# A projection in eight column blocks a tile, with attention heads turned in pairs

## The diff under test

The 16 gate columns lie in `w_in` just ahead of the attention's columns in the weights' layout in SBUF, so that the blocks become eight: 512 columns (16 gates and the first 496 of queries and keys), 272, and six of 512. VectorE reads the gates from the first block. Rotated heads h and h + 4 are put side by side, so that one transpose turns both: heads 0 to 3 land on partitions 0 to 63, heads 4 to 7 on 64 to 127, and the two key heads in the same way. The six turned groups become five. Keys, cached keys and queries in the attention keep this layout, and scores read the half of the partitions that belongs to the head's key group. The SyncE loop over the tiles' stores is written out.

```diff
@@ -73,6 +73,12 @@
+def group_rows(h):
+
+    kv = h // (AH // AKV)
+    return slice(kv * AD, (kv + 1) * AD)
...
+GA = IN_W
...
-        qat = room(6 * D, AH * P, AD)
+        qat = room(6 * D, 4 * P)
...
-        ZB = [(A0, 512, "d"), (A0 + 512, 256, "d"), (S0, 512, "a"), (U0, 512, "a"), (Q0, 512, "d"),
-              (K0, 512, "a"), (V0, 512, "d"), (O0, 512, "a"), (G0, 16, "d")]
+        ZB = [(GA, 512, "d"), (GA + 512, 272, "d"), (S0, 512, "a"), (U0, 512, "a"), (Q0, 512, "d"),
+              (K0, 512, "a"), (V0, 512, "d"), (O0, 512, "a")]
         NZ = len(ZB)
-        NT = 6
+        NT = 5
+        last_on_bank = [max(j for j in range(NZ) if j % 3 == b) for b in range(3)]
         per = {"d": sum(b[2] == "d" for b in ZB), "a": sum(b[2] == "a" for b in ZB)}
         rank = [sum(c[2] == b[2] for c in ZB[:j + 1]) for j, b in enumerate(ZB)]
         zsem = {"d": z_dve, "a": z_act}
 
         def weights(k, c0, n):
 
-            if U0 <= c0 < A0:
+            if c0 >= GA:
+                return keep.big[:, k, G0 + c0 - GA:G0 + c0 - GA + n]
+            if c0 >= U0:
                 return keep.w_us[:, k, c0 - U0:c0 - U0 + n]
-            at = c0 if c0 < U0 else c0 - A0 + U0
-            return keep.big[:, k, at:at + n]
+            return keep.big[:, k, c0:c0 + n]
 
         @block.sync
...
-                sp.wait_ge(t_out, t * NT + 2)
+                sp.wait_ge(t_out, t * NT + 1)
                 sp.dma_start(row(T["qat"], t), qat[:]).then_inc(st_qa, 16)
+                sp.wait_ge(t_out, t * NT + 4)
+                sp.dma_start(row(T["qkt"], t), qkt[:]).then_inc(st_qk, 16)
                 sp.wait_ge(t_out, t * NT + 5)
-                sp.dma_start(row(T["qkt"], t), qkt[:]).then_inc(st_qk, 16)
-                sp.wait_ge(t_out, t * NT + 6)
                 sp.dma_start(row(T["yct"], t), yct[:]).then_inc(st_yc, 16)
 
-            stores(0)
-            with sp.Fori(0, LAT) as i:
-                stores(i + 1)
+            for t in range(TILES):
+                stores(t)
...
@@ -369,7 +377,7 @@
                 pe.wait_ge(ht_done, 2 * t + 2)
                 for j, (c0, n, _) in enumerate(ZB):
                     if not is_first(t) or j >= 3:
-                        prev = j - 3 if j >= 3 else j - 3 + NZ
+                        prev = j - 3 if j >= 3 else last_on_bank[j]
                         eng = ZB[prev][2]
                         back = t if j >= 3 else t - 1
                         pe.wait_ge(zsem[eng], back * per[eng] + rank[prev])
@@ -381,23 +389,18 @@
                 if not last:
                     turn(t + 1)
 
-                def group(g, n, src, ready, value, rows=P):
+                def group(g, n, src, ready, value):
                     pe.wait_ge(ready, value)
                     if not is_first(t) or g >= 2:
-                        pe.wait_ge(t_out, t * NT + g - 1)
+                        pe.wait_ge(t_out, t * NT + max(g - 1, 0))
                     for a in range(n):
-                        dst = ps_t[g % 2][0:rows, a * P:(a + 1) * P]
-                        if rows < P:
-                            tr = nc.tensor.matmul(dst, src(a), ident[:], start=True, stop=True)
-                        else:
-                            tr = nc.tensor.transpose(dst, src(a), ident[:])
+                        tr = nc.tensor.transpose(ps_t[g % 2][:, a * P:(a + 1) * P], src(a), ident[:])
                     tr.then_inc(t_done, 1)
 
-                group(0, 4, lambda a: qr[:, a, :], qr_done, t + 1, AD)
-                group(1, 4, lambda a: qr[:, 4 + a, :], qr_done, t + 1, AD)
-                group(2, 2, lambda a: qr[:, 8 + a, :], qr_done, t + 1, AD)
-                group(3, 4, lambda a: qkv[:, a * P:(a + 1) * P], z_dve, t * per["d"] + rank[4])
-                group(4, 4, lambda a: qkv[:, MIX + a * P:MIX + (a + 1) * P], z_act, t * per["a"] + rank[5])
+                group(0, 4, lambda a: qr[:, 2 * a:2 * a + 2, :].rearrange("p h d -> p (h d)"), qr_done, t + 1)
+                group(1, 1, lambda a: qr[:, 8:10, :].rearrange("p h d -> p (h d)"), qr_done, t + 1)
+                group(2, 4, lambda a: qkv[:, a * P:(a + 1) * P], z_dve, t * per["d"] + rank[4])
+                group(3, 4, lambda a: qkv[:, MIX + a * P:MIX + (a + 1) * P], z_act, t * per["a"] + rank[5])
                 pe.wait_ge(vr_done, t + 1)
                 if is_first(t):
                     pe.wait_ge(ws_done, 1)
@@ -406,7 +409,7 @@
                 for g in range(4):
                     mm = nc.tensor.matmul(ps_m[:, g * P:(g + 1) * P], wst[:, g, :], vr[:, g * P:(g + 1) * P], start=True, stop=True)
                 mm.then_inc(gm_done, 1)
-                group(5, 4, lambda a: yc[:, a * P:(a + 1) * P], yc_done, t + 1)
+                group(4, 4, lambda a: yc[:, a * P:(a + 1) * P], yc_done, t + 1)
 
             turn(0)
             tile(0)
...
                     turned(t + 1)
-                outs = [(qat[:, 0:512], ps_t[0][0:AD, :], st_qa), (qat[:, 512:1024], ps_t[1][0:AD, :], None),
-                        (kat[:, :, bass.ds(t * P, P)], ps_t[0][0:AD, 0:256].rearrange("p (k n) -> p k n", k=2), None),
-                        (qkt[:, 0:512], ps_t[1][:], st_qk), (qkt[:, 512:1024], ps_t[0][:], None),
-                        (yct[:], ps_t[1][:], st_yc)]
+                outs = [(qat[:], ps_t[0][:], st_qa), (cols(kat, t * P, P), ps_t[1][:, 0:P], None),
+                        (qkt[:, 0:512], ps_t[0][:], st_qk), (qkt[:, 512:1024], ps_t[1][:], None),
+                        (yct[:], ps_t[0][:], st_yc)]
                 for g, (dst, src, stored) in enumerate(outs):
                     act.wait_ge(t_done, t * NT + g + 1)
...
+            paired = lambda ap: ap.rearrange("p (a b) d -> p b a d", b=2)
+
             def scale_rows():
...
-                nc.vector.tensor_copy(qka[:, 0:512], ps_z[0][:]).then_inc(z_dve, 1)
+                nc.vector.tensor_tensor(cols(gates[:].rearrange("p t g -> p (t g)"), t * 16, 16), ps_z[0][:, 0:16], gb[:], ALU.add)
+                nc.vector.tensor_copy(qka[:, 0:496], ps_z[0][:, 16:512]).then_inc(z_dve, 1)
                 dve.wait_ge(z_done, t * NZ + 2)
-                nc.vector.tensor_copy(cols(va[:].rearrange("p t n -> p (t n)"), t * P, P), ps_z[1][:, P:2 * P])
+                nc.vector.tensor_copy(cols(va[:].rearrange("p t n -> p (t n)"), t * P, P), ps_z[1][:, 16 + P:16 + 2 * P])
                 if not is_first(t):
                     dve.wait_ge(st_new, 32)
-                nc.vector.tensor_copy(qka[:, 512:768], ps_z[1][:, 0:256]).then_inc(z_dve, 1)
+                nc.vector.tensor_copy(qka[:, 496:768], ps_z[1][:, 0:272]).then_inc(z_dve, 1)
                 dve.wait_ge(z_dve, t * per["d"] + 2)
                 heads = qka[:, 0:640].rearrange("p (h d) -> p h d", h=10)
                 if is_first(t):
-                    nc.vector.tensor_copy(qr[:], heads).then_inc(qr_done, 1)
+                    nc.vector.tensor_copy(paired(qr[:, 0:8, :]), heads[:, 0:8, :].rearrange("p (b a) d -> p b a d", b=2))
+                    nc.vector.tensor_copy(qr[:, 8:10, :], heads[:, 8:10, :]).then_inc(qr_done, 1)
                 else:
 
                     dve.wait_ge(rope_in, 16 * t)
@@ -517,7 +523,10 @@
                             last = nc.vector.tensor_tensor(rot_s[:, :, a, b, :], split[:, :, a, 1 - b, :],
                                                            sine[:, a, b, :].unsqueeze(1).to_broadcast([P, 10, 16]), ALU.mult)
                     s.link(last)
-                    nc.vector.tensor_tensor(qr[:], rot_c[:], rot_s[:].rearrange("p h a b c -> p h (a b c)"), ALU.add).then_inc(qr_done, 1)
+                    turned_s = rot_s[:].rearrange("p h a b c -> p h (a b c)")
+                    nc.vector.tensor_tensor(paired(qr[:, 0:8, :]), rot_c[:, 0:8, :].rearrange("p (b a) d -> p b a d", b=2),
+                                            turned_s[:, 0:8, :].rearrange("p (b a) d -> p b a d", b=2), ALU.add)
+                    nc.vector.tensor_tensor(qr[:, 8:10, :], rot_c[:, 8:10, :], turned_s[:, 8:10, :], ALU.add).then_inc(qr_done, 1)
 
                 dve.wait_ge(ssv_done, t + 1)
                 nc.vector.tensor_scalar(ss[:, 4:5], ss[:, 3:4], 1.0 / MIX, EPS, ALU.mult, ALU.add).then_inc(msv_done, 1)
...
-                dve.wait_ge(z_done, t * NZ + 9)
-                nc.vector.tensor_tensor(cols(gates[:].rearrange("p t g -> p (t g)"), t * 16, 16), ps_z[2][:, 0:16], gb[:], ALU.add).then_inc(z_dve, 1)
...
-        qat = [keep.merged_or_w[0:AD, 0:D], keep.merged_or_w[0:AD, D:2 * D], keep.spare[0:AD, 0:D]]
+        qat = [keep.merged_or_w[:, 0:MIX], keep.merged_or_w[:, D:D + MIX], keep.spare[:, 0:MIX]]
...
-            for k in range(AKV):
-                tr = nc.tensor.transpose(ps_t[0][0:AD, k * P:(k + 1) * P], ck[:, k * AD:(k + 1) * AD], ident[:])
-            tr.then_inc(ckt_t, 1)
+            nc.tensor.transpose(ps_t[0][:, 0:P], ck[:], ident[:]).then_inc(ckt_t, 1)
...
                     pe.wait_ge(top_done, u - 2)
```

(32 more changed lines are left out.)

## What the kernel has to compute

```python
z = h @ P['w_in']
sizes = [MIX_W] * 4 + [4 * M_HEADS] + [MIX_W] * 3 + [A_KVW] * 2      # 512 x 4, 16, 512 x 3, 128 x 2
qm, km, vm, om, gm, uc, vc, qa, ka, va = jnp.split(z, np.cumsum(sizes)[:-1].tolist(), axis=-1)
...
g = gm.reshape(B, S, 4, M_HEADS).astype(f32) + P['b_gates_m'].astype(f32)
...
y_c = chunk_mlp(uc, vc, P['w_spatial'], P['b_spatial'])
q_a = qa.reshape(B, S, A_HEADS, A_DH)                                # 8 query heads of 64
k_a = ka.reshape(B, S, A_KV, A_DH)                                   # 2 key heads of 64
...
    y_a = latent_attention(axial_rope(q_a), axial_rope(k_a), v_a, ctx[0], ctx[1], P['sink'])
```

## The kernel as it stood

| | before |
|---|---|
| time, median of three runs | 4578.28 us |
| the profiled execution's own span | 4571.0 us |
| TensorE busy | 4044.6 us (88%) |
| VectorE busy | 3051.4 us (67%) |
| GpSimd busy | 1868.9 us (41%) |
| ScalarE busy | 1070.1 us (23%) |
| projection products (line 379), first and last start | 102.1 and 656.0 us |

### One profiled run, no edit

One profiled execution on the slowest core, in us unless ns is written; L12 is line 12 of the kernel. 1 busy time (PEld: TensorE's weight loads), 2 busy tenths in 40 slices (PEclk: granted clock), 3 DMA queues, 4 the chain that ended last, 5 costly groups with the idle time before them and its releaser, 6 DMA issues.

```text
span 4571.0 us, 42447 instructions
## 1 busy us (share of the span) xinstructions
PE 4044.6 (88%) x13230; PEld 2190.7 (48%) x13230; DVE 3051.4 (67%) x6572; ACT 1070.1 (23%) x2389; POOL 1868.9 (41%) x1524
## 2 busy tenths in 40 slices
PE   5999998799999887899786989988989998899993
PEld 1455546666645555555453444444434444444441
DVE  0111117633326986696676888999899888988798
ACT  0111113334401255577561101010101110011110
POOL 0000000100000023115135777777777776778784
PEclk8999999689999998899988999999999999999997
DMA  8111125522255378558559999999999999999996
GB/s 308 54 47 47 52 86 162 165 66 74 60 184 169 99 268 297 181 179 333 185 205 351 375 348 332 361 375 336 341 357 360 368 337 338 354 374 398 370 392 244
DMA packets 557101, 1134.97 MB, mean 248 GB/s; under 512 B 44364, under 2 KB 305996, under 8 KB 551776
## 3 DMA queue, kind: packets, MB, share of 16 engines
q0 software_dynamic: 187312, 680.61, 39.6%
q1 hardware_dynamic: 354616, 408.99, 27.1%
q10 hardware_dynamic: 14976, 43.00, 2.4%
HBM read 1048.12 MB, written 84.33 MB: 248 GB/s over the span
## 4 chain that ended last, share of the span: by engine, by line
PE 25%; DVE 21%; POOL 11%; DMA 10%; issue 9%; ACT 1%; SPq 1%; DVEq 0%; ACTq 0%; POOLq 0%
POOL late L1780 10%; DVE tl_acc L2333 6%; DMA late<-in_peer_u,ids 6%; PE tl_ps L1878 5%; PE tl_ps L1948 4%; DVE late L2326 4%; PE tl_ps L2053 3%; PE tl_ps L2039 3%; PE tl_ps L1896 2%; PE tl_ps L1921 2%; DMA big<-in_peer_u 2%; PE tl_ps L1999 2%; DMA late<-in_peer_v,ids 1%; PE tl_ps L1852 1%; POOL big L1792 1%
## 5 line engine op out<-in xcount | busy, mean ns | idle before, releaser
L1780 POOL DMA_INDIRECT late<-in_peer_u,ids x640 | 856.8, 1339 | 857.8 <-DVE late L2326 637.9
L2053 PE MATMUL tl_ps<-big 128*128 128x512 f32 x2048 | 944.8, 616 | 145.3 <-POOL big L1792 139.9
L1780 POOL DMA_INDIRECT late<-in_peer_v,ids x640 | 760.9, 1189 | 416.3 <-DVE tl_acc L2333 244.6
L2333 DVE SCALAR_TENSOR_TENSOR tl_acc<-late,big,tl_acc 128x1024 f32<-128x1024 f32 x640 | 861.0, 1345 | 93.4 <-DMA late<-in_peer_v,ids 40.2
L2326 DVE SCALAR_TENSOR_TENSOR late<-late,tl_h2g 128x1024 f32<-128x1024 f32 x640 | 812.9, 1305 | 156.2 <-DMA late<-in_peer_u,ids 152.1
L2039 PE MATMUL tl_ps<-big 128*128 128x512 f32 x2048 | 906.7, 596 | 0.0
L2053 PEld LDWEIGHTS tl_ps<-big 128*128 128x128 f32 x2048 | 403.0, 198 | 670.5 <-issue 511.4
L2039 PEld LDWEIGHTS tl_ps<-big 128*128 128x128 f32 x2048 | 382.4, 192 | 433.1 <-issue 433.1
L1878 PE MATMUL tl_ps<-big 128*128 128x384 f32 x1152 | 399.0, 497 | 7.2 <-ACT tl_route_or_g L2114 4.9
L2232 ACT COPY big<-tl_ps 128x512 f32<-128x512 f32 x256 | 138.2, 589 | 1042.8 <-PE tl_ps L2026 1042.7
L379 PE MATMUL pj_ps_z<-big,late 128*128 128x512 f32 (+2 forms) x1008 | 364.3, 520 | 9.1 <-DMA big<-in_w_in 8.4
(11 more groups left out here) (314 smaller groups left out, 4069.4 us busy)
## 6 DMA issues: line engine op xcount, KB each, us to landing
big<-in_peer_u SPq DMA_DIRECT2D x128, 512.0 KB, 7.3
big<-in_peer_v SPq DMA_DIRECT2D x128, 512.0 KB, 9.3
big<-in_w_merge SPq DMA_DIRECT2D x72, 512.0 KB, 4.0
s_g<-late ACTq DMA_DIRECT2D x32, 1024.0 KB, 6.2
tl_route_or_g<-s_g SPq DMA_DIRECT2D x32, 1024.0 KB, 22.1
big<-in_w_peer_q SPq DMA_DIRECT2D x48, 512.0 KB, 5.7
big<-in_w_branch SPq DMA_DIRECT2D x72, 256.0 KB, 4.4
late<-in_w_ada SPq DMA_DIRECT2D x8, 2048.0 KB, 8.0
```

The costliest lines, as they stand in the source:

```text
L1780: nc.gpsimd.indirect_dma_start(ring[:, n % R, :], None, table[0], bass.IndirectOffsetOnAxis(ap=keep.ids[:, at:at + 1], axis=0)).then_inc(r ...
L2053: mm = nc.tensor.matmul(ps_o[v % 2][:, b, :], w[:, slot, i * P:(i + 1) * P], vch[:, slot, b * 512:(b + 1) * 512], start=(c == 0), stop=(c ...
L2333: nc.vector.scalar_tensor_tensor(out=acc[:], in0=ring[:, n % R, :], scalar=wts[:, k:k + 1], in1=acc[:], op0=ALU.mult, op1=ALU.add).then_in ...
```

## On the chip

Run time went down by 0.62%.

| | before | after |
|---|---|---|
| median time, five runs each | 4578.28 us (4576.15 to 4586.65) | 4548.63 us (4543.83 to 4562.14) |
| ratio | 1 | 0.9938, 95% interval 0.9924 to 0.9953 |
| span of the profiled execution | 4571.0 us | 4542.2 us |
| TensorE busy in it | 4044.6 us | 4006.0 us |

The account below looks back on a forecast made before the run. TensorE was taken to set the pace in the projection; 1.52 - 0.23 + 0.9 = 2.2 us a tile, some 20 us over nine, gave 4558 us, 8 times in 10 between 4549 and 4568.

Parts of the forecast that it names:

- TensorE's own order in the projection: Projection, eight like tiles in a row: TensorE sets the pace, busy 473.94 of 488 us; what leaves it should leave the run.
- the gate block: Last blocks of each projection tile: removing the separate block of 16 gate columns saves 1.52 us a tile.
- the tail between tiles: TensorE between projection tiles: 7.60 us falls to about 6.7 with heads turned in pairs, a gain of 0.9.
- The wider second block: Second block of each projection tile: growing from 256 to 272 columns costs about 0.23 us more.
- the write of the sigmoid: ScalarE between projection tiles: the gate sigmoid's write, formerly hidden, must come before the next tile's halves; no separate size given.
- not all of the turning time saved would be won: Between tiles: five turns take some 0.7 us instead of 2.41, but ScalarE's writes keep part of that 1.7 us.
- Attention was forecast to stay as it was: Attention: scores on partitions 64 to 127 cost what they did; larger query loads across partitions change little.
- VectorE's added copy and split sum: VectorE: the added copy and the split of the rotation's last sum lie off the path; no size given.
- The way to a slower kernel: Attention's start moves, its low-clock stretch grows by a third, giving back about 30 us, near 4588 us; slower overall: 0.06.

## Review

### Why the prediction was right in its cause and short in its size

The prediction was 4558 us, a gain of 20 us, all of it in the projection; the median is 4548.63 us, a gain of 29.65, and lies 0.4 us below the low end of the stated range, 4549 us. That margin is within the spread of the runs: the five runs after go from 4543.83 to 4562.14 us, and 23 other runs of the kernel before had a median of 4572.96 us, 5.3 less than the five compared here. The way and the mechanism were right, the sum was too small: 2.2 us a tile against a measured 2.83, 20 us in the projection against 25.8. Another 2.6 us came from the mLSTM, which the forecast left out and whose code the change does not touch; that part of the size was not foreseen at all.

The main cause of the measured outcome is TensorE's own order in the projection: from the first tile's last blocks to the mLSTM's first turn the kernel took 526.56 us before and 500.77 after, 25.8 of the 28.8 us between the two profiled executions. Each tile lost the gate block's eight products (1.70 us) and 1.34 us of the tail between tiles, where TensorE waits for ScalarE's writes of the turned heads. With the gate columns moved alone this stretch took 512.06 us, with the heads paired alone 515.12; the two gains, 14.5 and 11.4 us, add up to the whole. Both of these kernels also had the loop of stores written out, which by itself left the stretch at 526.51 us.

- The gate block: forecast at 1.52 us a tile, measured 1.70. The forecast subtracted lengths of merged lines (29.32 - 27.80), and a line's length runs past the start of the next one. From start to start the last five blocks took 29.17 us and the four that are left 27.47. In the gate block 15 weight loads followed one another in 1.75 us, where blocks of 512 columns leave 0.24 us between two, so the block paid for its weight loads and not for its 16 columns. The Trainium skill, page "TensorE: Matmul & The Clock Gate", section "LDWEIGHTS (loading the stationary operand)", gives a load's time as its columns over 1.2 in ns. An estimate by that page is 107 ns for 128 columns, and the 16 loads of a gate block (eight products of two records) would make 1.71 us. The trace agrees in the pace, 1.70 us for the 16; the record of a single load there lasts longer, 0.19 us.
- The wider second block: forecast +0.23 us, measured +0.21.
- The tail between tiles: this is the term that failed most. The forecast was from 7.60 to about 6.7 us, a gain of 0.9; measured, 6.26, a gain of 1.34. The 6.7 was an estimate without a length for every link, so its error can't be split among them. The order was right: sigmoid, two halves of the next rows, first turned group on ScalarE, and only then TensorE. What it took as a new cost, the write of the sigmoid (0.60 us) once no gate block hides it, cost nothing. ScalarE had to wait for the first half of the next rows in any case; its copy began 0.80 us into the tail before and 0.77 after. With the gates moved alone the tail was 7.48 us, no longer than before; with the gate block put back behind paired heads it was 6.36, no shorter. The turns of the queries and keys began 2.39 us into the tail instead of 3.63.
- That not all of the turning time saved would be won was right: five turns take 0.71 us instead of ten products' 2.41, 1.70 less, and with the heads paired alone 1.24 of it came through (the tail from 7.60 to 6.36 us). The last 0.10 of the 1.34 came with the gate block's leaving, as did 0.12 without pairs. With four needless turns added to each tile but the first, the wait for ScalarE shrank from 0.80 to 0.37 us and the tile stayed at 58.09 us. So it is ScalarE's write that now limits that place.
- Attention was forecast to stay as it was, and did: 120.03 us before, 120.06 after, score products of 844 ns in both. In the section "Why this matters for your kernels" of the same page, the Trainium skill says that a product over few rows takes as long as one over all, and that products gain when they lie in different row groups and run at once. The trace agrees with the first: between 760 and 1250 us of the kernel before, products with 384 columns took 484 ns over 64 rows (the scores) and 486 and 495 ns in two lines over 128. Reading partitions 64 to 127 changed no product's time. A head's two score products lie in the same half, and the second claim was not tried here.
- VectorE's added copy and split sum were forecast to lie off the path, and did: TensorE's wait for VectorE in the tail went from 1.39 to 1.29 us.
- The way to a slower kernel, a stretch of low clock in attention longer by a third, did not come, and no row had shown why it should grow by that much: the granted clock was 0.50 there, the 1.2 GHz level, over 120.0 us before and over 120.1 after. The stage only moved forward.
- Outside the forecast: the mLSTM took 170.23 us before and 167.67 after. About half of this, 1.31 us, is the wait for the attention's sinks at its end, 8.77 us before and 7.46 after. It goes with SyncE, whose issue of that load took 1.93 us before, 1.66 with the store loop alone written out, and 0.42 in the kernel after and the three other experiments. The wait for the conditioning weights fell too, from 6.65 to 5.32 us, but won nothing: the product behind it began 29.84 us into the stage before and 29.85 after. In the six profiled kernels the stage took 166.47 to 167.75 us wherever the gates come from the first block, and 169.95 to 171.49 where they come from a block of their own, but the two extremes have a reason of their own: the shortest (gates moved alone) had a granted clock of 0.84 from 53 to 70 us into the stage, where the others had 0.63 to 0.69, and the longest (heads paired alone) had 0.69 from 46 to 53 us, where the others had 0.77 to 0.91. So the grouping does not show that the gates shorten the stage; what makes the issue and the clock differ stays open.
- The rest of the run, some 3614 us, kept its length in the two profiled executions (3614.19 and 3614.01), so that what was won early arrived at the end. In the four other kernels it ranged from 3610.07 to 3618.68 us, which is more than the difference between 28.8 by the spans and 29.65 us by the medians.

### What to carry to other kernels

A narrow column block on a busy TensorE costs its weight loads, here 1.70 us for 16 columns against 0.21 us for the same 16 beside wider ones: put narrow columns into a neighbouring block. Where a chain passes from TensorE to another engine and back, write down when each link could start at the earliest, and not only how long it lasts; a new piece that falls into a wait, as the sigmoid's 0.60 us here, costs nothing. Take the cost of a block from start to start of the merged lines, not from their lengths.

### What was not expected of the hardware

Ten products with the identity, which turn 64 rows each, took 2.41 us as twenty records; five transposes of 128 rows took 0.71 us as five. So a half-size head turned as a product cost 0.24 us and a full-size transpose 0.14. And a block of 16 columns took 1.70 us for eight products, 0.21 us each, a quarter of the 0.86 us (6.87 / 8) of a product of 512 columns. The transposes and the gate block are near what was forecast (0.7 and 1.52 us). What no forecast had is that the mLSTM, a stage whose code is the same in all six profiled kernels, ranged from 166.47 to 171.49 us with its granted clock and one load's issue.
